# Dealing six projection groups of the second head pair among the input tiles, and moving all values of the second stride ahead of the first attention window

**Profiler page.** How to read it: one execution, slowest core, us unless ns; L and a number is a source line. 1 busy time by engine, 2 the same in 40 slices (tenths; PEclk the granted TensorE clock), 3 DMA queues, 4 the chain that set the end, 5 groups by cost and what they waited for, 6 DMA issues and landing times.

```text
span 1004.7 us, 17830 instructions; the slowest of 8 cores (986.9 to 1004.7 us)
## 1 busy us (share of the span) xinstructions
PE 945.9 (94%) x6160; PEld 473.4 (47%) x6160; DVE 422.7 (42%) x636; ACT 486.4 (48%) x736; POOL 193.7 (19%) x190
## 2 busy tenths in 40 slices
PE   2797999999999999999999699998799999999996
PEld 2564456554656655544444233333344444444443
DVE  4522335655334563444343254543222222222376
ACT  5745664454664445566666466563122222222333
POOL 0100000002110000221111223232533343333200
PEclk9998999999999999999999899999999999999998
DMA  9974341414523335643436533327342061110295
GB/s 240 259 127 115 81 82 35 93 25 97 106 54 72 57 75 110 152 86 47 88 51 124 77 55 50 59 35 105 105 77 51 1 97 31 23 20 1 95 320 193
DMA packets 46807, 89.62 MB, mean 89 GB/s; under 512 B 16256, under 2 KB 25472, under 8 KB 46080
## 3 DMA queue, kind: packets, MB, share of 16 engines
q1 hardware_dynamic: 38368, 58.07, 23.2%
q0 software_dynamic: 8352, 30.41, 18.6%
HBM read 100.71 MB, written 8.55 MB: 109 GB/s over the span
## 4 chain that ended last, share of the span: by engine, by line
PE 79%; DMA 11%; SPq 3%; DVE 3%; issue 2%; ACT 2%; POOL 0%; DVEq 0%; ACTq 0%; POOLq 0%
PE psall L1000 29%; PE psall L1095 15%; PE psall L978 8%; PE psall L1106 8%; PE psall L1120 6%; DMA scr_f<-cB 4%; PE psall L1027 4%; PE psall L1053 3%; DMA arena<-arena 2%; PE psall L1013 2%; PE psall L1038 2%; DMA accn<-x 1%; DMA arena<-g_pre 1%; DMA arena<-scr_f 1%; DMA cB<-arena 1%
## 5 line engine op out<-in xcount | busy, mean ns | idle before, releaser
L1000 PE MATMUL psall<-hT,ring 128*128 128x512 bf16 x1568 | 370.0, 383 | 2.5 <-DVE hT L1293 2.5
L1000 PEld LDWEIGHTS psall<-hT,ring 128*128 128x128 bf16 x1568 | 143.2, 98 | 181.0 <-issue 30.7
L1209 ACT ACTIVATE pt<-psall 128x1024 bf16<-128x1024 f32 (+3 forms) x176 | 167.6, 952 | 45.2 <-PE psall L1013 20.6
L1095 PE MATMUL psall<-hT,ring 128*128 128x512 bf16 x736 | 174.6, 380 | 0.0
L1237 ACT ACTIVATE arena<-psall,mb_sb 128x512 f32<-128x512 f32 x92 | 63.2, 687 | 186.2 <-PE psall L1095 186.2
L1371 DVE SCALAR_TENSOR_TENSOR arena<-arena,psall 128x512 f32<-128x512 f32 x96 | 66.0, 687 | 179.4 <-PE psall L1106 174.2
L1178 ACT ACTIVATE arena<-psall 128x512 bf16<-128x512 f32 x128 | 76.5, 598 | 108.2 <-PE psall L1000 108.2
L978 PE MATMUL psall<-ring,hT 128*128 128x256 bf16 x1024 | 122.2, 274 | 6.1 <-DVE hT L1293 6.0
L978 PEld LDWEIGHTS psall<-ring,hT 128*128 128x128 bf16 x1024 | 104.3, 114 | 20.1 <-issue 11.0
L1095 PEld LDWEIGHTS psall<-hT,ring 128*128 128x128 bf16 x736 | 72.3, 98 | 87.6 <-issue 1.4
L1323 DVE TENSOR_TENSOR pt<-pt,maskA 128x896 bf16<-128x896 bf16 (+1 forms) x80 | 54.6, 684 | 114.4 <-ACT pt L1209 114.4
(11 more groups left out here) (96 smaller groups left out, 845.9 us busy)
## 6 DMA issues: line engine op xcount, KB each, us to landing
ring<-w_in POOLq DMA_DIRECT2D x44, 512.0 KB, 7.2
out<-hT SPq DMA_DIRECT2D x16, 512.0 KB, 3.5
arena<-arena SPq DMA_DIRECT2D x96, 64.0 KB, 2.6
accn<-x SPq DMA_DIRECT2D x8, 512.0 KB, 13.1
accd<-x SPq DMA_DIRECT2D x8, 512.0 KB, 15.5
accd<-scr_a SPq DMA_DIRECT2D x8, 512.0 KB, 6.7
arena<-scr_f SPq DMA_DIRECT2D x32, 128.0 KB, 3.4
arena<-scr_f SPq DMA_DIRECT2D x16, 256.0 KB, 5.7
```

The source lines that it names most:

```text
L1000: m = e.matmul(o, lhsT=wv[:, c, col:col + 128], rhs=hT[:, c, j["tb"] * 512:(j["tb"] + 1) * 512], start=(c == 0), stop=(c == 7))
L1095: m = e.matmul(bank(b0), lhsT=wv[:, c, a["nc4"] % 2 * 128:a["nc4"] % 2 * 128 + 128], rhs=hT[:, c, sl], start=(c == 0), stop=(c == 7))
L1209: e.activation(out=ps[j["ip"]][:, :, lo:hi], in_=sv[:, :, lo:hi], func=AF.Exp, scale=sc_c if kind == "scoreC" else 0.125).then_inc(s_exp, 1)
```

**Starting point.**

- time, median of 3 runs: 1002.52 us (998.53 to 1005.77)
- the profiled execution's own time: 1005.74 us
- span of its slowest core: 1004.7 us
- TensorE busy: 945.9 us (94%)
- ScalarE / VectorE / GpSimd busy: 486.4 (48%) / 422.7 (42%) / 193.7 us (19%)
- chain that ended last: PE 79%, DMA 11%, SyncE's queue 3%, VectorE 3%
- projection matmuls, line 1000: 1568 in 370.0 us, 383 ns each

**Computes.**

```python
h = _rmsnorm(x, pre_norm[layer])
parts = jnp.split(h @ w_in[layer], split_at, axis=-1)
# A: dilated sliding-window attention; dilations 1, 4, 16; 8 heads of 64 each
for g, (window, dilation) in enumerate(DIL_CONFIGS):
    q = _rope_partial(_heads(parts[3 * g], DIL_HEADS), pos)      # rotary on 16 of 64 dims
    k = _rope_partial(_heads(parts[3 * g + 1], DIL_HEADS), pos)
    v = _heads(parts[3 * g + 2], DIL_HEADS)
    o, l = _dilated_attention(q, k, v, dilation, (window // 2) // dilation)
    ...
# B: neighbourhood attention, C: cross-attention into mem (256 tokens)
...
y = y @ w_out[layer]                # after the gates, branch projections and merge
x = x + _rmsnorm(y, post_norm[layer])
```

**Patch.** Six of the eight query and key groups of the second head pair (w = 1) are dealt among the x tiles. The two others (tb = 3, which start the rotary chains) become fillers, and all eight value groups of the second stride (`v_group(1, ...)`) are fillers too, where four of them were. The first window (w = 0) keeps 4 dense groups of 12.

```diff
     todo += [(it, qk_group(0, 0, tb)) for tb, it in enumerate((8, 9, 13, 18))]
     todo += [(it, qk_group(0, 1, tb)) for tb, it in enumerate((11, 12, 15, 19))]
+    q1, k1 = qk_groups(1, 0), qk_groups(1, 1)
+    todo += list(zip((9, 10, 14), q1)) + list(zip((12, 13, 16), k1))
     todo.sort(key=lambda e_: e_[0])
...
-    fill = qk_groups(1, 0) + [v_group(1, kp) for kp in range(4)]
+    fill = [q1[3]] + [v_group(1, kp) for kp in range(4)] + [k1[3]] + [v_group(1, kp) for kp in range(4, 8)]
     for n, f_ in enumerate(fill):
         if n == 2:
             P.add("rot", j=chain_k)
...
         if w < 2:
-            vl = [v_group(1, 4 + kp) for kp in range(4)] if w == 0 else []
+            vl = []
...
-        dense = qk_groups(w + 1, 1) + vl + qk_groups(w + 2, 0)
+        dense = (qk_groups(w + 1, 1) if w else []) + vl + qk_groups(w + 2, 0)
```

**Effect.** The edit cost 1.7% of the run time.

The changed kernel takes 1023.07 us (median) against 1001.26 us for the kernel before: a ratio of 1.0172, with a 95% interval of 1.0134 to 1.0209. Runs in which the cores of a die had a lower clock are left out of the ratios (one of the four of the changed kernel, 1177.13 us), and in the first four experiments, where cores 0 to 3 had it nearly throughout, times are of the slowest of cores 4 to 7.

What follows compares the result with a forecast made beforehand. The prediction took TensorE to bound the kernel nearly everywhere, with two idle gaps around the change. Its terms summed to 15 us later, less 9.5, about 5.5 us slower: 1008 us, range 999 to 1014.

Steps and rivals of the forecast that it cites:

- the x tiles would hide half of the six groups: Among the x tiles: 5 us of idle take about half of 11 us of groups; the stage ends some 5 us later.
- the first keys' scatter would be pushed behind the second query gather: SyncE's queue, before the first score: about 4 us of gather ahead; the scatter lands near 92 us instead of 82.4.
- the second keys' rotation would hold up the first masks: VectorE's order, first window: the rotation stands before the first masks, which move from 88.62 to about 104 us.
- the window, short of groups, would be 9 to 10 us shorter: First window behind its first mask: bound by score, exponential, mask turnaround, some 9 to 10 us shorter.
- All signs: Tiles' stage, first score and first masks later, 15 us in sum; the first window behind its first mask shorter by 9.5.

Runs made afterwards that it cites:

- the first four experiments: Changed kernel: second query gather put back (1.010), both chains put back (1.006); kernel before: late first keys' scatter (1002.0 us), all eight values as fillers (1002.9 us).

**Why the prediction was wrong.**

**The main cause.** The change moves TensorE's work out of a stretch that, for the most part, TensorE's work does not bound, and makes the stage of the x tiles and the wait for the rotary chains longer. From the first rotary gather to the second attention window the kernel before takes 52 us: 21 us to the first score, set by the rotary chain (gather, rotation, scatter), 8.4 us to the first value product, set by the first exponentials and masks, and 22.5 us in which TensorE has no idle time. With seven eighths of six projection groups simply left out of the first two parts, the kernel took 1.0028 of before; with four value groups alone moved ahead of the window, 1002.9 us against 1002.8. So moving this work away had next to nothing to gain, while the stage of the x tiles, which got six groups, became 9.0 us longer, and the stretch from the first gather to the second window 8.2 us longer (60.2 us), because the change reordered the rotary chains: with the chains put back and all groups left where the change put them, it took 51 us and the kernel 1.006 of before, where the changed kernel took 1.0172.

**That the x tiles would hide half of the six groups: wrong, this term was mis-sized.** The prediction took their 5 us of idle time as free, so that 11 us of groups would cost 5; they cost 9.0 us (first gather at 62.4 and 71.4 us). The idle time was no gap to fill: it stayed at 4.7 us, with new waits for ScalarE's evictions. With one matmul of eight left in each group the stage still took 41.0 us against 33.4 before, with 6.1 us of waiting for the eviction of earlier values. The step that failed is reading idle time as capacity. Each group also needs one of four PSUM banks and 0.6 us of ScalarE, and the planner sets the evictions of a step behind the next tile's square and the copy of a transposed tile in ScalarE's order. That copy waits for the transposes, which in TensorE's order now stand behind two query or key groups in some steps, where it was one. Core 4 among the tiles, one wait before and two after (total, times, longest):

```profile
ACT hT L1157 <- PE psall L955: 5.8, 3, 2.4
```

```profile
ACT hT L1159 <- PE psall L957: 12.5, 4, 4.5
PE psall L980 <- ACT arena L1167: 2.5, 2, 1.3
```

ScalarE waits 6.7 us longer for transposes, and TensorE then waits for the evictions behind them. Whether more banks or earlier evictions would shorten the stage wasn't tried.

**That the first keys' scatter would be pushed behind the second query gather: right, mis-sized.** The prediction added about 4.6 us from the first gather to the first score (92 less 82.4, less 5); it was 10.4 us (21.1 to 31.6), the largest miss in the sum. Issuing that one gather behind the scatter again, with nothing else put back, gave about 6 of them. Most of the rest is that the first rotation comes later, as follows. The queue's order in itself costs little: in the kernel before, the scatter issued 6 us later, behind the second query gather, brought the first score 1.8 us later and no change of the whole time (1002.0 against 1002.8 us). What was overlooked is that the change also moves loads. The first pair's query weights are done with when the second pair's last query group is, now the first filler and not the fourth, so the next 512 KB of weights are issued 3.2 us after the first gather and not 8.4 us. GpSimd's weight loads up to the first score and the first rotation on VectorE, before and after (core 4, whose first gathers are at 61.72 and 71.32 us):

```profile
70.13 0.53 POOL L1406 DMA_DIRECT2D ring<-w_in  x1 [9.82 <-PE psall L1000]
...
67.94 1.29 DVE L1314 TENSOR_TENSOR arena<-arena 128x512 f32<-128x512 bf16 x2 [9.89 <-DMA arena<-arena]
```

```profile
74.55 0.53 POOL L1408 DMA_DIRECT2D ring<-w_in  x1 [4.65 <-PE psall L1002]
83.26 0.53 POOL L1408 DMA_DIRECT2D ring<-w_in  x1 [8.19 <-PE psall L1002]
90.25 0.53 POOL L1408 DMA_DIRECT2D ring<-w_in  x1 [6.46 <-PE psall L980]
...
80.25 1.29 DVE L1316 TENSOR_TENSOR arena<-arena 128x512 f32<-128x512 bf16 x2 [12.61 <-DMA arena<-arena]
```

The first rotation, which needs the gather's rows, starts 8.9 us after the gather's first issue (80.25) where it took 6.2 (67.94); over the eight cores it is 8.9 to 11.8 us against 6.2 to 6.3. With seven eighths of the six groups left out at their old places, where that weight load also comes early (4.2 us after the gather), the first rotation came 9.4 to 10.8 us after the gather on six of the eight cores (6.5 and 6.8 on two), and no group had moved. The Trainium skill, page "DMA: Bandwidth & Descriptors", section "Issuing engines are not separate DMA queues", says that transfers started by different engines run on the same 16 DMA engines and interleave. These rows fit that (6.2 against 8.9 us), but no run here moved the weight loads alone, so that they delay the gather is argued and not shown.

**That the second keys' rotation would hold up the first masks: right.** Forecast for about 104 us, the first masks came at 112.66 (core 4), since the start was later; from first score to first value product it is 12.1 us instead of 8.4, and 9.4 with both chains put back, the keys' into the window.

**That the window, short of groups, would be 9 to 10 us shorter: mis-sized, it gave 6.0.** Behind the first value product it takes 16.5 us instead of 22.5. 2.1 us of it TensorE waits for exponentials, and its granted clock is 0.81 there: up to about 3 us (0.19 x 16.5, an estimate) are the clock. It was at 0.50 to 0.64 in the 12 us before, at its lower level of 1.2 GHz for most of them, after waits of 12 to 15 us. The prediction's sum had no term for the clock. The Trainium skill, page "TensorE: Matmul & The Clock Gate", section "Part 1: The HAM clock gate", says that the clock is halved when TensorE has been idle; the rows agree (1.00 among the tiles, 0.50 to 0.64 behind the waits).

The terms measured (tiles, wait for the first score, first masks, rest of the window) are 9.0 + 10.4 + 3.7 - 6.0 = 17.1 us against a forecast of about 5 + 5 + 5 - 9.5 = 5.5. All signs were right; the sum failed by the sizes of the first two and the last, and the third came out smaller than forecast.

**What stays open.** With the chains put back, the second window starts about 9 us later than before, but the kernel ends only 6 us later; where the 3 us come back wasn't settled, except that on cores 4 to 7 the windows near 430 us still start some 10 us later, so it is behind these. No run puts the six groups among the tiles and leaves all else as it was, and none moves the loads of weights or of mem alone. The 1.006 is of the slowest of cores 4 to 7 and the 1.0172 of all eight, from different executions.

**What to carry to other kernels.**

Before work is moved out of a stretch, find out whether that work bounds it: leaving it out altogether is one run, and here it would have shown that there was nothing to gain (1.0028 of before). Idle time of the busiest engine among in-order queues can be the latency of a loop through other engines, and work put into it can lengthen the loop (evictions, banks): here the idle time stayed at 4.7 us and the stage grew by 9.0 us. And with each group go its triggers: what it releases (a weight slot and the next load) and what it issues in an in-order queue (a gather that waits) move too.

**What the runs showed that was not expected.**

Taking 10 us of matmuls away made the following 9 groups of the window slower: 24.8 us instead of 22.5 at a granted clock of 0.90, after 11.3 us of waiting. Here idle time of TensorE was paid for a second time behind the wait.

The same scatter of two transfers let the first score start 7.7 us after its issue with 1.5 MB of loads issued 2.5 us ahead of it, and 3.2 us after it with those loads issued 9 us ahead (core 4).
